# A projection job split into tiles and placed inside the modulation's weight load

### What is the reference?

```python
for l in range(DEPTH):                      # DEPTH = 1
    sh_x, sc_x, gt_x = jnp.split((jax.nn.silu(c) @ w_ada[l] + b_ada[l])[:, None, :], 3, axis=-1)
    sh_c, sc_c, gt_c = jnp.split(jax.nn.silu(c_ctx) @ w_ada[l] + b_ada[l], 3, axis=-1)
    h_x = rms_norm(x, norm_g[l]) * (1 + sc_x) + sh_x
    h_c = rms_norm(hc, norm_g[l]) * (1 + sc_c) + sh_c
    px = split_cols(h_x @ w_in[l])
    pc = split_cols(h_c @ w_in[l])
    oa, oa_c = mixer_a(px[0:4], pc[0:4], ...)       # q, k: rms_norm per head, rope
    ...
    x = x + gt_x * (jnp.concatenate([oa, ob, oc, od], axis=-1) @ w_out[l])
```

### What was edited?

The first two jobs trade places: the four-token-tile job of columns 512 to 1023 comes first, and six of its eight tiles run between the modulation's tiles, two in each sixteen of them. For that the modulation ring moves to nine slots away from `raw`, `whi` and `wlo`, its rows are accumulated in one bank (`bank[4]`) and kept in a ring of four, and rounds 0 to 11 run earlier. The two last tiles of that job follow two tiles of the next one. x and the context are loaded on ScalarE's queue behind c and two constants and ahead of the gains; their norms are taken apart (x, then context). The first eight gate tiles move from job 1 to every second tile of jobs 2 and 3.

```diff
-ADA_RING = 12
+ADA_RING = 9
-JOBS1 = [(0, 512, 2, None), (512, 512, 4, 0), (1024, 512, 2, None),
+JOBS1 = [(512, 512, 4, 0), (0, 512, 2, None), (1024, 512, 2, None),
...
-        MOD = at("mod_rows", 35840, [P, 2 * D])
-        ADA = at("ada_ring", 0, [P, ADA_RING, 1024])
+        MOD = at("mod_rows", 35840, [P, 4, W])
+        ADA = [at(f"ada_ring{i}", o, [P, 1024]) for i, o in enumerate(
+            (24576, 25600, 26624, 37888, 38912, 39936, 40960, 41984, 49984))]
...
-        X_ROUND = {27 + 2 * k + 6 * (k // 4): k for k in range(12)}
-        MOD_COLS = {16 * i + 18: i for i in range(3)}
+        MOD_COLS = {16 * i + 16: i for i in range(3)}
+        X_ROUND = {16 * (k // 4) + (18, 19, 21, 22)[k % 4]: k for k in range(12)}
+        IN1_LOAD = {16 * (k // 2) + (19, 24)[k % 2]: k for k in range(6)}
+        IN1_SPLIT = {16 * (k // 2) + (22, 27)[k % 2]: k for k in range(6)}
+        IN1_TILE = {16 * (k // 2) + (23, 31)[k % 2]: k for k in range(6)}
+        IN1_ORDER = ([(0, g) for g in range(6)] + [(1, 0), (1, 1), (0, 6), (0, 7)] + [(1, g) for g in range(2, 8)]
+                     + [(jj, g) for jj in range(2, 15) for g in range(8)])
...
-        def ada_bank(j):
-            return bank[0] if j % 2 == 0 else bank[4]
-
-        GATE_AT = {n: g for g, n in enumerate(8 * jj + i for jj in (1, 4, 5, 8) for i in range(8))}
+        GATE_AT = {n: g for g, n in enumerate([16, 18, 20, 22, 24, 26, 28, 30]
+                                              + [8 * jj + i for jj in (4, 5, 8) for i in range(8)])}
...
         def round_bank(r):
+            if r < R_KV:
+                return bank[6 + r % 2]
...
             for n in range(N_ADA):
+                slot = n % ADA_RING
                 if n >= ADA_RING:
                     sp.wait_ge(ada_used, n - (ADA_RING - 1))
-                sp.dma_start(ADA[:, ada_slot(n), :].rearrange("p (k n) -> p k n", k=2),
-                             ada_tile(n).rearrange("(k p) n -> p k n", p=P)).then_inc(ada_in[ada_slot(n)], 16)
+                sp.dma_start(ADA[slot][:, :].rearrange("p (k n) -> p k n", k=2),
+                             ada_tile(n).rearrange("(k p) n -> p k n", p=P)).then_inc(ada_in[slot], 16)
+                if n in IN1_LOAD:
+                    load_tile(IN1_LOAD[n], IN1_T[0][IN1_LOAD[n]])
...
+            act.dma_start(CROW[0:16, :], a["c"].rearrange("a (k p) -> (a k) p", p=P)).then_inc(s_rows, 16)
+            act.dma_start(CROW[16:32, :], a["c_ctx"].rearrange("(k p) -> k p", p=P)).then_inc(s_rows, 16)
             act.dma_start(ID[:, :], a["const"][:, K_ID:K_ID + P]).then_inc(s_start, 16)
             act.dma_start(SEL[:, :], a["const"][:, K_SEL:K_SEL + 2]).then_inc(s_start, 16)
...
+            act.dma_start(H0N[:, :, :], a["x"][0].rearrange("(t p) n -> p t n", p=P)).then_inc(s_x, 16)
+            act.dma_start(CX[:, :, :], a["ctx"][0].rearrange("(t p) n -> p t n", p=P)).then_inc(s_xc, 16)
...
+            def in1_tile(n):
+                jj, g = IN1_ORDER[n]
+                pe.wait_ge(xl_ready, R_X + 2 * g + 2)
+                tile(n, n % RING, lambda: token_major(banks_of(J_IN1 + jj), JOBS1[jj][2], 2, 2 * g, KD - 1, 512, 0, 512,
+                                                      n % RING))
+
             for n in range(N_ADA):
-                j, slot = n // 8, ada_slot(n)
-                if n % 8 == 0 and j >= 2:
-                    pe.wait_ge(evac, j - 1)
+                j, slot = n // 8, n % ADA_RING
+                if n % 8 == 0 and j >= 1:
+                    pe.wait_ge(evac, j)
                 pe.wait_ge(ada_in[slot], 16 * (n // ADA_RING + 1))
...
                     one_round(R_X, X_ROUND[n])
-            jobs(N_IN1, J_IN1, IN1_T, 512, 0, nts=[j[2] for j in JOBS1])
+                if n in IN1_TILE:
+                    in1_tile(IN1_TILE[n])
+            mod_columns(3)
+            one_round(R_X, 12)
+            one_round(R_X, 13)
+            pe.wait_ge(evac, J_IN1)
+            pe.wait_ge(s_bb, 4)
+            in1_tile(6)
+            one_round(R_X, 14)
+            one_round(R_X, 15)
+            for n in range(7, 16):
+                in1_tile(n)
+            jobs(16, J_IN1 + 2, IN1_T[2:], 512, 0, nts=[j[2] for j in JOBS1[2:]])
```

More of the change, by code:

```diff
@@ L259, in build @@
         se_exp = sem("tanh_ready")
-        s_start, s_rows, s_x, s_ctx = sem("start_loads"), sem("row_loads"), sem("x_load"), sem("ctx_load")
+        s_start, s_rows, s_x, s_xc, s_ctx = (sem("start_loads"), sem("row_loads"), sem("x_load"),
+                                              sem("ctx_x_load"), sem("ctx_load"))
         s_ct, s_ctc, s_silc = sem("ct_psum"), sem("ct_copied"), sem("silu_c")
@@ L267, in build @@
         s_colp, s_cols, s_modc = sem("cols_psum"), sem("cols_ready"), sem("mod_cols_psum")
+        s_xsq, s_xrs = sem("x_squares"), sem("x_rstd")
         s_rpb, s_rpbz, s_tab, s_bm = (sem("rpb_stored"), sem("rpb_rows_loaded"), sem("tables1"), sem("bias_loaded"))
@@ L330, in ada_tile @@
             return a["w_ada"][256 * g:256 * g + 256, part * D + i * W:part * D + (i + 1) * W]
-        def ada_slot(n):
-            return (n + 8) % ADA_RING
-        def ada_bank(j):
-            return bank[0] if j % 2 == 0 else bank[4]
-        GATE_AT = {n: g for g, n in enumerate(8 * jj + i for jj in (1, 4, 5, 8) for i in range(8))}
+        GATE_AT = {n: g for g, n in enumerate([16, 18, 20, 22, 24, 26, 28, 30]
+                                              + [8 * jj + i for jj in (4, 5, 8) for i in range(8)])}
         def round_bank(r):
+            if r < R_KV:
+                return bank[6 + r % 2]
             return bank[((4, 5, 6, 7) if R_UP <= r < R_PP else (2, 3, 6, 7))[r % 4]]
@@ L368, in build @@
                                                             ("in1", "kv", "o1", "in2", "o2", "dn", "pp", "pg"))
-        for first, jobs in ((N_IN1, IN1_T), (N_KV, KV_T), (N_O1, O1_T),
+        for n, (jj, g) in enumerate(IN1_ORDER):
+            TILES.append(floats(IN1_T[jj][g]))
+            if g == 7:
+                LAST[n] = J_IN1 + jj
+        for first, jobs in ((N_KV, KV_T), (N_O1, O1_T),
                             (N_IN2, IN2_T), (N_O2, O2_T), (N_UP, [[(0, 0, 2, 0, W)] * 8] * 22), (N_DN, DN_T),
@@ L492, in load @@
             def load(n, dst, src, slot, first=False):
-                if first:
-                    sp.wait_ge(ada_used, 52 + n + 1)
-                else:
+                if not first:
                     sp.wait_ge(lo_ready, n - (RING - 1))
@@ L521, in load_gate @@
                                  "(k p) n -> p k n", p=P)).then_inc(gw_in[g % 2], 16)
-            for first, jobs in ((N_IN1, IN1_T), (N_KV, KV_T), (N_O1, O1_T), (N_IN2, IN2_T), (N_O2, O2_T)):
+            for n in range(6, N_KV):
+                jj, g = IN1_ORDER[n]
+                load_tile(n, IN1_T[jj][g])
+                if n in GATE_AT:
+                    load_gate(GATE_AT[n])
+            for first, jobs in ((N_KV, KV_T), (N_O1, O1_T), (N_IN2, IN2_T), (N_O2, O2_T)):
                 n = first
@@ L527, in _ @@
                         load_tile(n, tile)
-                        if n in GATE_AT:
-                            load_gate(GATE_AT[n])
                         n += 1
@@ L592, in _ @@
             g.dma_start(rpb_dram, RPB[0:64, :, :, :].rearrange("p h r c -> p (h r c)")).then_inc(s_rpb, 16)
-            roots(32, 4, D)
+            g.wait_ge(s_xsq, 1)
+            own(nc.gpsimd.tensor_scalar(ST[:, 32:34], ST[:, 32:34], 1.0 / D, EPS, ALU.mult, ALU.add))
+            nc.gpsimd.tensor_tensor(ST[:, 32:34], ST[:, 32:34], half[:, 0:2], ALU.pow).then_inc(s_xrs, 1)
+            roots(34, 2, D)
             g.wait_ge(xl_ready, R_KV)
@@ L688, in hi @@
                 act.wait_ge(w_in[slot], count)
-                if isinstance(n, int) and n < RING:
-                    act.wait_ge(ada_used, 56 + n + 1)
-                else:
+                if not (isinstance(n, int) and n < RING):
                     act.wait_ge(tile_used, n - (RING - 1))
@@ L700, in copy, with phase @@
                 return nc.scalar.activation(dst, src, ACT.Copy)
-            def phase(first, end, copy_out, later=None, moving=None):
-                for n in range(first + 2, end + 2):
+            def phase(first, end, copy_out, later=None, moving=None, begin=None):
+                for n in range(begin or first + 2, end + 2):
                     if moving is not None and n - 2 - first < len(ROUNDS[moving]):
                         one_round(moving, n - 2 - first)
-                    if 2 <= n < 6:
-                        one_round(R_X, 10 + n)
                     split(n)
@@ L797, in copy_pt @@
                 copy(buf[:, u % 2, :], bank[2 + u % 2][:, :]).then_inc(pt_copied, 1)
+            act.dma_start(CROW[0:16, :], a["c"].rearrange("a (k p) -> (a k) p", p=P)).then_inc(s_rows, 16)
+            act.dma_start(CROW[16:32, :], a["c_ctx"].rearrange("(k p) -> k p", p=P)).then_inc(s_rows, 16)
             act.dma_start(ID[:, :], a["const"][:, K_ID:K_ID + P]).then_inc(s_start, 16)
```

(74 more changed lines are left out.)

### Where does the old version spend its time?

The page is one execution under the profiler, slowest core; times in us unless marked ns, Lnnn a source line. Parts: engine busy times, 40 slices in busy tenths (PEclk is TensorE's granted clock), DMA queues, the critical chain, the costliest instruction groups (busy, mean ns, idle before and its releaser), DMA issues.

```text
span 2367.9 us, 33304 instructions
## 1 busy us (share of the span) xinstructions
PE 2250.5 (95%) x13134; PEld 1927.3 (81%) x13134; DVE 1397.2 (59%) x1943; ACT 983.2 (42%) x1407; POOL 141.4 (6%) x123
## 2 busy tenths in 40 slices
PE   5899999998799899999889999999999999999998
PEld 1387888996568788998669888899999999788877
DVE  1357665544745577676656544667767776544455
ACT  2333232334544444444346544434444443344453
POOL 1000000002300021000140000000000000000000
PEclk8999999999999999999989999999999999999999
DMA  9975565543025566556400466556665665666655
GB/s 368 346 222 171 187 202 176 145 131 90 1 91 166 146 182 205 175 177 194 135 1 1 146 203 193 149 177 186 177 192 171 186 183 164 206 192 193 193 163 166
DMA packets 209084, 399.86 MB, mean 169 GB/s; under 512 B 15257, under 2 KB 23965, under 8 KB 208012
## 3 DMA queue, kind: packets, MB, share of 16 engines
q1 hardware_dynamic: 205520, 386.71, 52.2%
q0 software_dynamic: 2160, 7.20, 1.2%
q10 hardware_dynamic: 1292, 4.41, 0.5%
HBM read 395.25 MB, written 3.01 MB: 168 GB/s over the span
## 4 chain that ended last, share of the span: by engine, by line
PE 87%; DVE 5%; DMA 4%; ACT 2%; issue 1%; POOL 1%; SPq 0%; DVEq 0%; ACTq 0%
PE bank L1765 51%; PE bank L1776 27%; DMA ada_ring<-in_w_ada 4%; PE bank L2049 1%; PE bank L1878 1%; PE bank L1861 1%; PE bank L2062 1%; DVE wlo L1087 1%; PE bank L1939 1%; PE bank L1928 1%; PE bank L1905 1%; PE bank L1870 0%; DVE m_ring L1584 0%; PE bank L1996 0%; PE bank L2017 0%
## 5 line engine op out<-in xcount | busy, mean ns | idle before, releaser
L1087 DVE TENSOR_TENSOR wlo<-raw,whi 128x1024 fp32r<-128x1024 f32 (+2 forms) x649 | 773.5, 1204 | 585.5 <-ACT whi L693 571.0
L693 ACT ACTIVATE whi<-raw 128x1024 fp32r<-128x1024 f32 (+2 forms) x649 | 669.5, 1045 | 860.1 <-PE bank L1765 417.6
L1765 PE MATMUL bank<-whi,xl 128*128 128x512 f32 (+2 forms) x1904 | 733.5, 385 | 20.1 <-DVE wlo L1087 9.9
L1765 PE MATMUL bank<-wlo,xh 128*128 128x512 f32 (+2 forms) x1904 | 727.5, 382 | 0.0
L1765 PE MATMUL bank<-whi,xh 128*128 128x512 f32 (+2 forms) x1904 | 727.5, 382 | 0.0
L1776 PE MATMUL bank<-xl,whi 128*128 128x256 f32 x1792 | 507.8, 283 | 0.3 <-DVE xl L1136 0.3
L1776 PE MATMUL bank<-xh,whi 128*128 128x256 f32 x1792 | 507.3, 283 | 0.0
L1776 PE MATMUL bank<-xh,wlo 128*128 128x256 f32 x1792 | 507.2, 283 | 0.0
L1765 PEld LDWEIGHTS bank<-whi,xl 128*128 128x128 f32 x1904 | 358.8, 188 | 94.3 <-DVE wlo L1087 12.5
L1765 PEld LDWEIGHTS bank<-wlo,xh 128*128 128x128 f32 x1904 | 358.6, 188 | 68.0
L1765 PEld LDWEIGHTS bank<-whi,xh 128*128 128x128 f32 x1904 | 359.0, 189 | 65.7
(11 more groups left out here) (311 smaller groups left out, 1593.4 us busy)
## 6 DMA issues: line engine op xcount, KB each, us to landing
raw<-in_w_in SPq DMA_DIRECT2D x216, 512.0 KB, 4.4
raw<-in_w_up SPq DMA_DIRECT2D x176, 512.0 KB, 3.7
raw<-in_w_out SPq DMA_DIRECT2D x96, 512.0 KB, 4.6
raw<-in_w_down SPq DMA_DIRECT2D x88, 512.0 KB, 4.7
ada_ring<-in_w_ada SPq DMA_DIRECT2D x64, 512.0 KB, 11.6
gate_w<-in_w_ada SPq DMA_DIRECT2D x32, 512.0 KB, 3.9
raw<-in_w_ple_gate SPq DMA_DIRECT2D x32, 512.0 KB, 4.8
raw<-in_w_in SPq DMA_DIRECT2D x16, 384.0 KB, 3.2
```

The lines of the kernel that those rows point to most:

```text
L693: nc.scalar.activation(whi[:, slot, 0:size], raw[:, slot, 0:size], ACT.Copy).then_inc(hi_ready, 1)
L1087: tt_(wlo[:, slot, 0:size], raw[:, slot, 0:size], whi[:, slot, 0:size].bitcast(F32), ALU.subtract).then_inc(lo_ready, 1)
L1765: ins = mm(b4[tt][:, 0:width], x[:, o:o + P], w, start=k == 0 and i == 0, stop=k == last and i == 2)
```

### What were the times without the change?

| | us |
|---|---|
| median of 3 runs | 2372.67 (2372.0 to 2375.76) |
| profiled execution, its own time | 2369.74 |
| its span | 2367.9 |
| TensorE (PE) busy | 2250.5 (95%) |
| VectorE (DVE) busy | 1397.2 (59%) |
| ScalarE (ACT) busy | 983.2 (42%) |
| mean of DMA moved | 169 GB/s |

### Did it help?

New time over old: 0.9988, so close to no change.

| | before | after |
|---|---|---|
| median of 20 runs, us | 2372.63 (2371.13 to 2375.76) | 2370.16 (2367.91 to 2373.71) |
| profiled execution, its own time | 2369.74 | 2370.29 |
| its span | 2367.9 | 2368.5 |

The ratio is 0.9988 with the 95% interval [0.9983, 0.9994]: 2.5 us faster. That is small and on the side that the prediction did not take (2373.0, 0.3 us slower than before). The two profiled executions do not show it, because the one of before is 2.9 us quicker than its own median, so sums over a single pair of traces carry an error of that size here.

A forecast was written before the change was run, and what follows sets the result against it. The prediction took the weight load as bound by DMA before and by TensorE after, and VectorE as nearly full beside mixer A's heads. 2372.7 - 5.5 + 5.8 gave 2373 us, range 2366 to 2378.5.

The forecast's parts named there:

- the sum: Whole kernel: 2372.7 us before, minus 5.5 won in the weight load, plus 5.8 lost to gate tiles, gives 2373.
- the sign: Whole kernel against before: forecast 2373 us, with chances faster 0.26, same 0.46, slower 0.28.
- the size of the win in the load: Modulation weight load: six projection tiles moved into it win about 5.5 us, after pipeline refills.
- The gate tiles cost time: Beside mixer A's heads: four moved gate tiles, 6 us, delay splits TensorE waits for, taking back about 5.8 us.
- The load turns from DMA-bound to TensorE-bound: Modulation weight load from near 42 us: TensorE needs 94 us, while the DMA brings its tiles in 73.
- The cap: Weight load: the win can be no more than TensorE's old idle time between 40 and 120 us, 8.5 us.
- The predicted end of the load, 136 us: Weight load: ends near 136 us with 33 us of projection done, against 107 with none.

### Why the sum lay near and the sign was missed

The prediction set a win of 5.5 us in the weight load against 5.8 us lost beside mixer A's heads, and forecast 0.3 us slower. The kernel is 2.5 us faster (2372.63 to 2370.16) because six projection tiles now run while the modulation weights stream in: the load wins 8.8 us, and the moved gate tiles take back 6.4. The step that failed is the size of the win in the load.

**The gate tiles cost time: right, and near in size.** Moving eight gate tiles into the two jobs beside mixer A's heads was to cost 5.8 us, as four of them, 1.5 us each, would delay the splits that TensorE waits for. Moved alone, in the kernel before, they cost 6.4 us (2379.01 against 2372.63), and the changed kernel with these tiles at later jobs is 6.4 us quicker (2363.79 against 2370.16). In the traces TensorE's waits for VectorE's splits there are 6.6 us with them and 1.2 us without, and the chain of waits of the changed kernel holds four gate tiles of 1.4 us between 174 and 218 us, as many as forecast. The two sides agree, but each is known to 2 or 3 us only, so a small interaction with the rest of the change would not show.

**The load turns from DMA-bound to TensorE-bound: right, but for three waits.** The chain of waits of the changed kernel has no DMA wait in the load from 51.5 us on. The weight stream stood at 0 GB/s for stretches with the ring full (from 95 to 98 us), and TensorE waited for it for 1.5 us between 42 and 147 us; for three splits it waited 9.3 us. With the six tiles behind the load instead of inside it, the load was again bound by its DMA and the kernel took 2383.0 us, 12.8 more than with them inside. The tiles inside the load are the cause of the win; the smaller ring, the single bank, the loads of projection weights and the new order by themselves cost 4.0 us (2383.0 against 2379.01, both with the gate tiles beside the heads).

**The size of the win in the load: this is the step that failed.** It was put at 5.5 us and capped at 8.5, the idle time of TensorE between 40 and 120 us before the change. (The prediction's own ends of the load, 107 and 136 us with 33 us of projection done, would have given 4.) It is 8.8 with the gate tiles kept away from the heads (2372.63 to 2363.79) and 8.9 with them beside the heads in both kernels (2379.01 to 2370.16). The interval of the first, 5.0 to 10.9 us, reaches below 5.5; in the second pair no execution of the changed kernel (2373.71 at most) is as slow as any of the other (2376.12 at least). And the cap is no cap: with one split moved ahead of two transposition rounds the changed kernel took 2358.14 us, 14.5 below before with the gate tiles still beside the heads. With their 6.4 us that would make 20.9 us won in the load, an estimate by addition; in that kernel's trace the sixteenth projection tile ends at 162.2 us, against 179.6 and 181.6 in two traces of the old load, 17 to 19 us earlier.

The cap counted a modulation tile as 1.05 us of TensorE's work, as each tile had taken that arrived alone in the trace of before. With eight in the ring they take 3.57 us, 0.45 each. A tile's products write two of the four quarters of the output partitions (32 each) and the next tile's the other two, and the trace shows products of different quarters overlapping: in the first 0.45 us of a lone tile two matmul instructions start, and in the first 0.45 us of a queue four do, each of about 0.6 us (the modulation's line alone, in the changed kernel: window, length, PE, PEld, granted clock, DMA share, GB/s):

```profile
51.40:51.85 0.45, 0.35 (x2) 0.14 (x4) 1.00 1.10 401
65.80:66.25 0.45, 0.38 (x4) 0.16 (x8) 1.00 0.18 68
```

The Trainium skill, page "TensorE: Matmul & The Clock Gate", section "Part 3: Packing small matmuls — row/col tiling", says that products in different 32-wide tiles of the array run at the same time. The trace agrees: a queued tile takes less than a lone one by a factor of 2.3.

**The predicted end of the load, 136 us, was met (135.64) by luck, as errors cancel.** These are the chief ones. The 24 queued tiles save 24 x 0.6 = 14.4 us. Against that stand three waits of 3.1 us, 9.3 together, for the first split of each pair: ScalarE and VectorE come to that split only after two transposition rounds, and these wait for TensorE. And the three projection tiles after these waits take 7.16, 7.32 and 7.33 us instead of 5.66, 4.8 together, as the granted clock falls to 1.2 GHz in them (0.50 from 121 to 123 us, in the third). Moving only that split two places earlier removed both (waits for splits 10.7 to 1.4 us, tiles 5.67 us at a granted clock of 1.00) and 12.0 us of the kernel.

**A sum taken from one trace.** The profiled execution of before was 2.9 us quicker than the median of its kind. The same load in the trace of the kernel before with only its gate tiles moved had its DMA end at 106.49, 0.4 us later, but its first projection tile ran at a granted clock of 0.72 and then 0.50 and took 4.57 us against 3.01, and the work behind it began 2.0 us later. The trace of the changed kernel in turn had one more tile at the lower clock than the trace of that kernel with its gate tiles at later jobs (7.16 against 5.72 us for the first tile). At the end of the sixteenth projection tile the pair of profiled executions gives the load a win near 5.7 us, close to the 5.5 forecast: from 119.50 + 60.1 = 179.6, an estimate for before with the 60.1 us that the same 264 products took with the gate tiles moved, to 146.43 + 27.50 = 173.9. The two other traces, of the same two loads, give 9.7 (121.48 + 60.1 = 181.6 to 144.40 + 27.48 = 171.9). The medians, with 8.8, lie between. With two terms of 5.5 and 5.8 us against each other, the sign hung on this. As the queue's gain was eaten by the waits and the slow tiles, these differences between executions are what four traces show for the step from 5.5 to 8.8; how many executions of each kernel have such a fall of the clock was not counted, so this part stays open.

### What carries over to other kernels?

Before idle time is taken as the most that overlapped work can win, see whether the busy time beside it is work: operations that arrive one by one may take less each once they are queued, and a stretch of the trace in which they are queued shows by how much. When work moves into a load, look where the engines that prepare it (here ScalarE and VectorE with the split) stand in their own order against TensorE: a wait of 3 us cost up to 1.6 us more in clock. Small work that is moved to make room should go where its engine is idle in the trace: eight gate tiles of 1.5 us cost 6.4 us beside the heads' preparation, and 0.5 us of waits where VectorE had room. And a forecast of a few microseconds needs more than one trace of the kernel before: here two traces of the same load lay 2.0 us apart.

### What did the runs show of the hardware?

- Products of 32 output partitions, 512 columns in fp32: 1.05 us for a lone tile of two, 0.45 us for one in a queue of eight tiles (3.57 us).
- The granted clock fell to 1.2 GHz after short idle times in some executions and not in others with the same order of work. After TensorE stood idle for 3.1 us in the changed kernel, it was granted 0.57 of its clock from 58 to 62 us; in the run with the gate tiles elsewhere, whose load is the same, it was granted 1.00 there after the same idle time:

```profile
58.00:62.00 4.00, 3.23 (x8) 2.58 (x9) 1.85 (x2) 0.80 (x1) 0.00 (x0) 0.57 1.06 388
```

```profile
58.00:62.00 4.00, 3.82 (x17) 3.19 (x18) 1.26 (x2) 0.20 (x1) 0.00 (x0) 1.00 1.05 387
```

  (a window of the changed kernel, then of that run: busy time of PE, PEld, DVE, ACT, POOL, granted clock, DMA share, GB/s.) Such a fall costs about 1.5 us here (a tile of 7.16 us against 5.72). The 20 executions of the changed kernel spread over 5.8 us, and the four of the kernel with the earlier split, whose trace was granted 1.00 from 50 to 165 us, over 0.7 us; that the falls make this spread was not shown.
